# Twelve remainder subtractions of a projection's weights moved from GpSimd to VectorE in one head

## The edit

In head 0 the remainders of own pieces 4 to 15 (counted from 0) are made by VectorE and no longer by GpSimd. The instruction is the same subtraction. It stands at the head of VectorE's slot, ahead of the other work of that slot: pieces 4 to 12 in slots 20 to 28, pieces 13 and 14 in slot 29, piece 15 in slot 30. TensorE waits for them on a new semaphore. To have one free, the semaphore of the squares in the input's normalisation is merged into another that ScalarE alone waits on; the waits there stay the same in order and meaning.

```diff
+        OWN_DVE = range(OWN_RING, KT)            # OWN_RING = 4, KT = 16
...
             def split_own(o):                      # GpSimd
+                if o in OWN_DVE:
+                    return
                 pool.wait_ge(own_hi_done, o + 1)
                 pool.tensor_tensor(own_lo[:, own_place(o), :], own_raw[:, own_place(o), :],
                                    own_hi[:, own_place(o), :].bitcast(F32), ALU.subtract).then_inc(own_lo_done, 1)
...
                 o = KT * m + kt                    # TensorE, own_step
-                pe.wait_ge(own_lo_done, o + 1)
+                if o in OWN_DVE:
+                    pe.wait_ge(own_lo_dve, o - OWN_DVE.start + 1)
+                else:
+                    pe.wait_ge(own_lo_done, o + 1 - sum(n < o for n in OWN_DVE))
...
+            def split_own(o):                      # VectorE
+                dve.wait_ge(own_hi_done, o + 1)
+                dve.tensor_tensor(own_lo[:, own_place(o), :], own_raw[:, own_place(o), :],
+                                  own_hi[:, own_place(o), :].bitcast(F32), ALU.subtract).then_inc(own_lo_dve, 1)
...
             for m in range(H):                     # VectorE
                 for slot in slots(m):
+                    for k in own_ahead(m, slot, 0):
+                        if KT * m + k in OWN_DVE:
+                            split_own(KT * m + k)
                     if 1 <= slot < TAPS:
                         conv_tap_of(m, 1, slot)
```

More of the change, by code:

```diff
@@ L205, in hybrid_block @@
         c_spread = sem("c_spread")
-        x_squared = sem("x_squared")
         x_norm = sem("x_norm")
@@ L229, in hybrid_block @@
         own_lo_done = sem("own_lo_done")
+        own_lo_dve = sem("own_lo_dve")
         own_used = sem("own_used")
@@ L1093, in _ @@
                                accum_out=x_ss[:, tb:tb + 1])\
-                    .then_inc(x_squared, 1)
-                act.wait_ge(x_squared, tb + 1)
+                    .then_inc(x_norm, 1)
+                act.wait_ge(x_norm, 3 * tb + 1)
                 act.activation(x_ln[:, tb:tb + 1], x_ss[:, tb:tb + 1], ACT.Ln, bias=eps[:, :], scale=1.0 / D)\
                     .then_inc(x_norm, 1)
-                act.wait_ge(x_norm, 2 * tb + 1)
+                act.wait_ge(x_norm, 3 * tb + 2)
                 act.activation(x_rstd[:, tb:tb + 1], x_ln[:, tb:tb + 1], ACT.Exp, scale=-0.5).then_inc(x_norm, 1)
-                act.wait_ge(x_norm, 2 * tb + 2)
+                act.wait_ge(x_norm, 3 * tb + 3)
                 if tb >= 2:
```

## The computation

```
mod = silu(c) @ w_ada + b_ada                    # shift, scale, gate
h = rmsnorm(x, norm_g) * (1 + scale) + shift
p = h @ w_in                                     # q, k, v, z of both branches, and gate columns
fox_o = forgetting_attention(fq, fk, fv, ff) * silu(fz)       # 8 heads of 128
gdn_o = gated_deltanet(gq, gk, gv, ga, gb) * silu(gz)         # 8 heads of 128, chunks of 64
y = x + gate * (concat(fox_o, gdn_o) @ w_out)
out = rmsnorm(y, final_g)
```

## The kernel as it stood

| what | value |
|---|---|
| median of 3 runs | 1174.07 us (1173.52 to 1174.51) |
| profiled execution | 1175.9 us, span of its slowest core (core 6) 1174.1 us |
| spans of the eight cores | 1158.3 to 1174.1 us |
| busy, core 6 | TensorE 1111.1 us (95%), VectorE 771.8 (66%), ScalarE 486.9 (41%), GpSimd 348.9 (30%) |
| 180 to 200 us | TensorE 16.49 of 20 us busy, VectorE 14.71, GpSimd 8.42; granted clock 0.91 |
| 200 to 220 us | TensorE 20.00 of 20 us busy, VectorE 19.53, GpSimd 17.29; granted clock 1.00 |
| 320 to 340 us | TensorE 16.34 of 20 us busy, VectorE 19.61; granted clock 0.96 |

### Its profile

One profiled execution on the slowest core, in us unless ns is written; L12 is line 12 of the kernel. 1 busy time (PEld: TensorE's weight loads), 2 busy tenths in 40 slices (PEclk: granted clock), 3 DMA queues, 4 the chain that ended last, 5 costly groups with the idle time before them and its releaser, 6 DMA issues.

```text
span 1174.1 us, 17013 instructions; the slowest of 8 cores (1158.3 to 1174.1 us)
## 1 busy us (share of the span) xinstructions
PE 1111.1 (95%) x6358; PEld 900.2 (77%) x6358; DVE 771.8 (66%) x1971; ACT 486.9 (41%) x827; POOL 348.9 (30%) x283
## 2 busy tenths in 40 slices
PE   6789898999989999999999999999999999999796
PEld 4756667878876788788878888788888887888675
DVE  2678888955986693659465856587237823694567
ACT  5663465343323333443243334243324333334545
POOL 0000015413441145314531254125512461145100
PEclk9979899999999999999999999999999999999898
DMA  8978943212344136413452255224311331137982
GB/s 266 337 264 284 330 141 105 71 36 82 109 117 134 54 100 175 131 51 104 136 161 64 65 151 154 90 60 119 93 45 46 111 114 48 43 99 203 294 258 78
DMA packets 59747, 156.14 MB, mean 133 GB/s; under 512 B 7161, under 2 KB 7161, under 8 KB 54161
## 3 DMA queue, kind: packets, MB, share of 16 engines
q1 hardware_dynamic: 59666, 155.07, 43.3%
HBM read 153.92 MB, written 1.12 MB: 132 GB/s over the span
## 4 chain that ended last, share of the span: by engine, by line
PE 74%; DVE 13%; DMA 7%; ACT 3%; issue 2%; SPq 1%; POOL 0%; DVEq 0%; ACTq 0%
PE ps L794 52%; PE ps L861 5%; DMA x_rows<-in_x_all 3%; PE ps L1016 2%; DVE ada L1408 2%; DMA ada<-in_w_mod 2%; PE ps L767 1%; PE ps L982 1%; PE ps L994 1%; DVE small L1624 1%; PE ps L940 1%; PE ps L885 1%; PE ps L857 1%; PE ps L759 1%; DVE small L1630 1%
## 5 line engine op out<-in xcount | busy, mean ns | idle before, releaser
L794 PE MATMUL ps<-lo_hi 128*128 128x512 f32 (+1 forms) x3168 | 810.3, 404 | 20.7 <-DVE lo_hi L1414 14.7
L794 PEld LDWEIGHTS ps<-lo_hi 128*128 128x128 f32 (+1 forms) x3168 | 576.8, 188 | 158.7 <-issue 38.5
L712 POOL TENSOR_TENSOR lo_hi<-raw,lo_hi 128x512 fp32r<-128x512 f32 x116 | 152.8, 1317 | 552.0 <-ACT lo_hi L1115 551.8
L717 POOL TENSOR_TENSOR lo_hi<-raw,lo_hi 128x512 fp32r<-128x512 f32 x128 | 173.4, 1366 | 145.0 <-ACT lo_hi L1125 144.7
L1125 ACT ACTIVATE lo_hi<-raw 128x512 fp32r<-128x512 f32 x128 | 80.0, 629 | 140.3 <-DMA raw<-in_w_own 136.9
L1115 ACT ACTIVATE lo_hi<-raw 128x512 fp32r<-128x512 f32 x116 | 72.3, 624 | 63.1 <-DMA raw<-in_w_main 63.0
L1408 DVE SCALAR_TENSOR_TENSOR ada<-ada,c_all 128x2048 f32<-128x2048 f32 x32 | 74.4, 2333 | 32.2 <-DMA ada<-in_w_mod 32.2
L1228 ACT ACTIVATE small<-ps 128x128 f32<-128x128 f32 x64 | 17.7, 276 | 187.2 <-PE ps L940 187.1
L861 PE MATMUL ps<-lo_hi 128*128 128x384 f32 x384 | 94.9, 355 | 0.0
L1624 DVE TENSOR_TENSOR small<-g_nt,small 128x24 f32<-128x24 f32 (+28 forms) x406 | 90.9, 262 | 1.0
L1630 DVE TENSOR_TENSOR small<-small 128x24 f32<-128x24 f32 (+28 forms) x406 | 82.5, 241 | 1.0
(11 more groups left out here) (271 smaller groups left out, 1361.5 us busy)
## 6 DMA issues: line engine op xcount, KB each, us to landing
ada<-in_w_mod SPq DMA_DIRECT2D x32, 1024.0 KB, 16.0
raw<-in_w_own SPq DMA_DIRECT2D x128, 256.0 KB, 3.4
raw<-in_w_main SPq DMA_DIRECT2D x116, 256.0 KB, 3.3
mixed<-in_w_gate SPq DMA_DIRECT2D x64, 256.0 KB, 3.3
wo_raw<-in_w_out SPq DMA_DIRECT2D x32, 512.0 KB, 9.1
x_rows<-in_x_all SPq DMA_DIRECT2D x8, 1024.0 KB, 21.6
rows_bc<-rows_scratch SPq DMA_DIRECT2D x15, 512.0 KB, 4.9
raw<-in_w_begin SPq DMA_DIRECT2D x8, 408.0 KB, 16.0
```

The lines of the kernel that those rows point to most:

```text
L712: pool.tensor_tensor(wr_lo[:, i % W_RING, :, :], w_raw[:, i % W_RING, :, :], wr_hi[:, i % W_RING, :, :].bitcast(F32), ALU.subtract).then_i ...
L717: pool.tensor_tensor(own_lo[:, own_place(o), :], own_raw[:, own_place(o), :], own_hi[:, own_place(o), :].bitcast(F32), ALU.subtract).then_ ...
L794: mm = pe.matmul(half(to, g), w, half(h[:, kt, :], g), start=(kt == 0 and n == 0), stop=(kt == KT - 1 and n == 2))
```

## Forecast, written ahead of the run

TensorE was taken to bound the stage, with the change hanging it on a lagging VectorE. A 6.4 us delay less a 3 us gain gave +3.4 us net; the forecast was 1177.8 us, range 1173.0 to 1181.0.

## Timing with the edit

Change in run time: +0.35%.

The changed kernel takes 1178.91 us (median of 15 runs) against 1174.40 us for the kernel before (15 runs on the same chips). The ratio is 1.0035, with a 95% interval of 1.0023 to 1.0047, so it is slower by about 4.1 us. The ratio and its interval leave out the one run of the change (1220.96 us) in which one die showed a clearly lower clock, so the two medians differ by slightly more than that.

The account below looks back on a forecast made before the run.

Parts of the forecast that it names:

- TensorE bound, VectorE far behind: Between 200 and 220 us TensorE is busy without a gap; VectorE reaches slot 27's head 12.4 us after step 11 starts.
- GpSimd's subtractions stretch VectorE's small operations: Small VectorE operations take 1.16 and 1.22 us against 0.19 us; each GpSimd subtraction of 1.37 us costs VectorE about 1 us.
- VectorE's own subtraction at 0.62 us: Each remainder VectorE makes itself costs it about 0.62 us, half of 1.235.
- Piece 11 late by 6.4 us, before the gain: Slot 27: without the stretches, main pieces' subtractions kept, piece 11 comes at about 215.8 us, 6.4 us after TensorE wants it.
- A gain of about 3 us at slot 20 (behind own step 3), passed on to VectorE: The 1.35 us wait goes, perhaps the slow matmuls too: about 3 us, and VectorE's chain starts earlier by as much.
- The clock after new waits: New TensorE waits may lower the clock, adding up to 1 or 2 us to the net loss.
- Nothing given back later: Later TensorE stalls follow its own pace, so little was seen that gives the loss back.

Follow-up runs that it names:

- the earlier places: Against the change: all twelve subtractions stay on VectorE but move up in its list (piece 8 into slot 23, 9 to 11 heading slots 24 to 26); 1177.34 us, ratio 1.0018.
- the fitted places: Against the kernel with earlier places: pieces 8, 11, 13 moved again so each subtraction ends before TensorE wants it, all twelve on VectorE; 1176.85 us, ratio 1.0012.

## Afterwards

### Why the prediction was right in direction and size, and which terms were off

The main cause is measured: TensorE now waits for VectorE's remainders from own step 8 on. With the first four of the twelve pieces alone on VectorE the sixteen own steps took 43.1 us on the median core and the kernel 1173.59 us (ratio 0.9991); with the last eight alone, 50.4 us and 1180.57 us (ratio 1.0046); with the change, 46.9 us, against 44.5 us before. With the remainders left out altogether it was 43.1 us, so the waits and what follows them cost 3.8 us of these steps ("the stage" below), and the relief of VectorE from GpSimd's subtractions gives back 1.4 us. Own step n is where TensorE first needs the remainder of piece n; times "after step 0" count from the start of the first of them.

- **The forecast.** 1177.8 us in a range of 1173.0 to 1181.0 us, slower at 0.64. Measured 1178.91 us and a ratio of 1.0035, or +4.1 us, against a forecast of +3.7 us. What lay behind the forecast was less exact than that.
- **TensorE bound, VectorE far behind.** The forecast read VectorE as 12.4 us behind TensorE where piece 11 is made. That VectorE is behind held, and it is what costs. With GpSimd making all remainders and VectorE setting only a mark of 0.06 us in the same places, TensorE waited 4.3 us at own step 8, where the two timelines of before show VectorE 4.4 us behind; the stage took 52.2 us and the kernel 1181.47 us. The 12.4 us could not be carried over, however: there TensorE found the mark for step 11 already set when it came, 43.4 us after step 0 and not 49.0 us. While it had waited at step 8, GpSimd ran out of pieces (4.3 us idle) and stopped stretching VectorE.
- **GpSimd's subtractions stretch VectorE's small operations.** This held: the 8 x 8 operation of 1.22 us took 0.16 us, the 128 x 1024 copy of 1.67 us took 0.69 us. (The forecast set the 1.22 us against 0.19 us, which belongs to another shape; like for like it is 0.16 us.) The Trainium skill, SBUF — State Buffer, section "SBUF: two separate sides", calls the port pair that VectorE and GpSimd share "an **exclusive lock**, not a bandwidth split", taken for a whole instruction by whichever starts first. With that rule the trace agrees: an operation of 0.16 us lasts about as long as GpSimd's one of 1.3 us when it meets it.
- **VectorE's own subtraction at 0.62 us.** It measured 0.68 us in the stage.
- **Piece 11 late by 6.4 us, before the gain.** This term was too large. Against the kernel with the remainders left out, whose step 11 began 35.1 us after step 0, the changed one began it at 38.6 us: 3.5 us late on the median core. The new waits stood at step 8 (1.5 us on five cores, 2.9 us on the three that had run at full clock up to there) and, on seven cores, at step 11 (1.25 us). The estimate had kept the stretching by GpSimd's subtractions of the main weight pieces, which stay on GpSimd, two of which fell on VectorE ahead of this point in the kernel before, at about 1.1 us each (an estimate from operations of 1.39 us that take 0.30 us otherwise). With the change VectorE was through earlier than they came: between its subtractions of pieces 8 and 11 GpSimd had nothing to do (206.4 to 216.7 us on core 6).
- **A gain of about 3 us at slot 20 (behind own step 3), passed on to VectorE.** The forecast took away TensorE's wait for line 1511 and the slow matmuls behind it. The sure part, the wait of 1.35 us ahead of line 1054's operation, came: on six cores that operation began 11.7 us after step 0 and not 13.1 us, and VectorE's first operation behind it 1.4 us sooner too. The rest failed. A core that ran at full clock from there reached step 7 24.2 us after step 0 (27.1 us before), but step 8 began at 30.3 us on such cores and on those with a short slow stretch alike. VectorE stood at the same place of its list on both kinds of core: each time it had waited 1.4 us for ScalarE's hi part of piece 6. What the clock gave early was waited away at step 8.
- **The clock after new waits.** The forecast allowed 1 to 2 us. Behind the 2.90 us wait one core ran at a granted clock of 0.57 over 8 us, but the other seven did not drop there, and its stage was 0.6 us longer than that of the others, since its wait at step 11 went. Behind the longer waits it was common: with the last eight pieces alone on VectorE six cores ran slow behind waits of 2.2 to 3.1 us, and with the marks all eight behind 4.3 us. Apart from that, on two cores of the changed kernel the matmuls behind slot 20 ran at the lower clock for longer, 3.78 us for four matmuls that take 1.98 us at the higher one, and their stage took 50.1 us. That varies between cores of one execution and is not shown to come from the change: it was so on one core before and on two with the remainders left out. The Trainium skill, TensorE: Matmul & The Clock Gate, section "Part 1: The HAM clock gate", says that the gate goes by how busy TensorE was recently. The trace agrees so far that these drops came behind idle time of 2.1 to 4.3 us (the shortest wait followed by one, at the earlier places, was 1.8 us), but other cores had the same idle time there and kept the higher clock, or fell for a shorter time.
- **Nothing given back later.** This held: from the end of the stage to the end of the kernel 950.9 us before and 950.7 us after, mean of the eight cores. In the stage the mean core lost 3.0 us and the median core 2.4 us; the measured 4.1 us is of the slowest core. Its interval (2.7 to 5.5 us, from the ratio) holds the mean.
- **Two errors that offset each other.** The loss was taken as 6.4 us and measured 3.8 us, the gain as 3 us and measured 1.4 us. Net, that is +2.4 us on the median core, where the terms gave +3.4 us. That the forecast of the time came within 0.4 us of the measured +4.1 us was in part luck.

Is it the place in VectorE's list, or VectorE's added work? Place has a part that is shown. The same twelve subtractions at earlier places gave a stage of 45.5 us, and placed by those times 46.2 us, so 0.7 to 1.4 us of the 3.8 us went by place alone; on cores that ran alike up to step 7, up to 2.2 us did (46.9 us with the change, 44.7 us at the fitted places, 43.1 us with the remainders left out). The kernel times are too coarse for this (ratios 1.0018 and 1.0012, with intervals that overlap that of the change). With these two orders the rest stayed: VectorE had no gap there, and GpSimd's main pieces still stretched it. No run separates added work from place further.

### What to carry to other kernels

Before a job on the critical path is given to another engine, compare where both engines stand in their lists at that time, not how busy they are on average: here VectorE was 12 us behind and cost nothing until TensorE had to wait for it. How late it will be afterwards cannot be read off the old timelines alone, since the new waits and the moved work change what stretches it: 12.4 us read became 3.5 us. Here the pieces whose turn came while VectorE was level with TensorE could move (43.1 us of stage against 44.5 us), and the eight behind them could not. VectorE, without idle time there, also passed every inserted operation on to the next one that was waited for, so that moving places moved the wait (from step 8 to step 9).

### What the runs showed of the hardware that was not expected

- A small VectorE operation between SBUF operands that meets a GpSimd subtraction lasts until that subtraction ends: in the kernel before three of them in a row took 1.16, 1.22 and 1.21 us, against 0.19 us; the three filled the time of three GpSimd subtractions in a row (207.39 to 211.05 us against 207.18 to 211.01 us on core 6). GpSimd's side is stretched as well: 1.52 and 1.57 us for a subtraction that takes 1.28 us otherwise. An operation with one input in PSUM was spared: eight VectorE operations of 128 x 128 that read PSUM and one SBUF tile (line 1588) took 2.16 us beside GpSimd's subtraction (at 403.36 us on core 6) as they took 2.15 us without it, while eight of the same kind that read two SBUF tiles (line 1551, at 393.05 us) took 3.27 us beside it.
- The same program shows the lower clock behind slot 20 on some cores and not on others in one execution: four matmuls at 3.78 us on 1 core of 8 before and on 2 of 8 after, at 1.98 to 2.1 us on the rest. It moves a core's stage by 2 to 3 us, as much as the change itself, so the stage of the median core told the kernels apart better than the time of the slowest core did.
